# Two-layer encoder trunk: normalised input kept as bf16 rows and transposed by the DMA crossbar on load

**Profile.** How to read it: one execution, slowest core, us unless ns; L and a number is a source line. 1 busy time by engine, 2 the same in 40 slices (tenths; PEclk the granted TensorE clock), 3 DMA queues, 4 the chain that set the end, 5 groups by cost and what they waited for, 6 DMA issues and landing times.

```text
span 5141.8 us, 99078 instructions; the slowest of 8 cores (5123.1 to 5141.8 us)
## 1 busy us (share of the span) xinstructions
PE 4950.6 (96%) x35352; PEld 2840.5 (55%) x35352; DVE 2628.2 (51%) x6834; ACT 1670.9 (32%) x4196; POOL 73.6 (1%) x145
## 2 busy tenths in 40 slices
PE   3999989999999999999989999999999999999999
PEld 2666645666656666544445555556666666664444
DVE  3567636677763111366663444567776712123444
ACT  1344324444443111122222333354444421111111
POOL 0000000000000000000000000000000000000000
PEclk7999999999999999999999999999999999999999
DMA  8778781222244545655567776611111332225554
GB/s 184 178 180 194 163 204 52 71 75 65 67 129 134 137 123 139 204 188 197 204 213 178 152 165 149 179 51 37 40 44 43 135 115 93 93 93 193 195 193 152
DMA packets 222707, 694.23 MB, mean 135 GB/s; under 512 B 24282, under 2 KB 159066, under 8 KB 176398
## 3 DMA queue, kind: packets, MB, share of 16 engines
q1 hardware_dynamic: 180990, 331.84, 23.1%
q0 software_dynamic: 14160, 146.85, 12.9%
q10 hardware_dynamic: 27072, 209.20, 11.5%
HBM read 572.45 MB, written 262.21 MB: 162 GB/s over the span
## 4 chain that ended last, share of the span: by engine, by line
PE 85%; DVE 5%; DMA 5%; issue 3%; ACT 1%; SPq 1%; DVEq 0%; ACTq 0%; POOLq 0%
PE bk L427 50%; PE bk L1334 12%; PE bk L1077 9%; PE bk L1234 4%; PE bk L670 4%; DMA ud<-arena 3%; DVE arena L1283 1%; PE bk L459 1%; DVE arena L462 1%; PE bk L986 1%; DVE arena L448 1%; PE bk L988 1%; PE bk L938 1%; PE bk L918 1%; PE bk L1050 1%
## 5 line engine op out<-in xcount | busy, mean ns | idle before, releaser
L427 PE MATMUL bk<-arena 128*128 128x384 bf16 x16896 | 2848.4, 328 | 26.5 <-DMA arena<-hTd 11.9
L427 PEld LDWEIGHTS bk<-arena 128*128 128x128 bf16 x16896 | 1642.2, 98 | 1119.8 <-issue 71.1
L1334 PE MATMUL bk<-arena 128*128 128x512 bf16 x4224 | 927.9, 381 | 7.9 <-DMA arena<-wb 7.9
L1334 PEld LDWEIGHTS bk<-arena 128*128 128x128 bf16 x4224 | 412.1, 98 | 495.9 <-issue 15.9
L1077 PE MATMUL bk<-arena 128*128 128x512 bf16 (+1 forms) x2176 | 491.6, 379 | 0.0
L1344 ACT ACTIVATE arena<-bk 128x512 bf16<-128x512 f32 x264 | 157.7, 597 | 763.9 <-DVE arena L1340 763.9
L866 DVE TENSOR_TENSOR arena<-bk,arena 128x384 bf16<-128x384 f32 x704 | 351.4, 548 | 84.9 <-PE bk L427 81.4
L1238 DVE TENSOR_TENSOR arena<-bk,arena 128x384 bf16<-128x384 f32 x176 | 98.1, 558 | 549.0 <-PE bk L1234 549.0
L1077 PEld LDWEIGHTS bk<-arena 128*128 128x128 bf16 (+1 forms) x2176 | 208.3, 99 | 228.5 <-issue 4.5
L1036 ACT ACTIVATE arena<-bk,st 128x128 bf16<-128x128 f32 (+1 forms) x544 | 239.3, 456 | 190.5 <-DVE st L1028 156.0
L1340 DVE TENSOR_TENSOR arena<-bk,arena 128x512 f32<-128x512 f32 x264 | 181.7, 688 | 205.1 <-PE bk L1334 204.2
(11 more groups left out here) (91 smaller groups left out, 3752.3 us busy)
## 6 DMA issues: line engine op xcount, KB each, us to landing
arena<-hTd SPq DMA_DIRECT2D x54, 1536.0 KB, 8.8
arena<-xin ACTq DMA_DIRECT2D x66, 1024.0 KB, 7.4
wb<-wall POOLq DMA_DIRECT2D x64, 1024.0 KB, 10.8
arena<-wb POOLq DMA_DIRECT2D x64, 1024.0 KB, 8.7
arena<-ud SPq DMA_DIRECT2D x320, 195.5 KB, 5.0
hTd<-arena ACTq DMA_DIRECT2D x22, 1536.0 KB, 12.1
ymd<-arena SPq DMA_DIRECT2D x44, 768.0 KB, 3.9
arena<-ymd SPq DMA_DIRECT2D x22, 1536.0 KB, 9.4
```

The costliest lines, as they stand in the source:

```text
L427: r = e.matmul(bank[b][:, :NT], lhsT=wv[:, kc, cc * 128:(cc + 1) * 128], rhs=hTb[hb][:, kc, :], start=(kc == 0), stop=(kc == 15))
L1334: r = e.matmul(bank[b][:], lhsT=ymv[z][:, kc, s * 128:(s + 1) * 128], rhs=wv[kc // 8][:, kc % 8, :], start=(kc == 0), stop=(kc == 15))
```

**Old kernel.**

| what | value |
|---|---|
| time, median of 3 runs | 5175.68 us (5143.65 to 5457.18) |
| the profiled execution's own time | 5143.34 us |
| its span on the slowest core | 5141.8 us (cores 5123.1 to 5141.8) |
| TensorE busy | 4950.6 us, 96% of the span |
| VectorE busy | 2628.2 us, 51% |
| ScalarE busy | 1670.9 us, 32% |
| chain that ended last | TensorE 85%, VectorE 5%, DMA 5%, issue 3% |
| HBM read and written | 572.45 MB, 262.21 MB |

**Task.**

```python
h = rms_norm(x, norm_pre)                      # the normalised input
z = h @ w_in                                   # 2048 -> 7168 columns
a, a_gate, g_conv, q, k, v, g_ret = split(z)
c = silu(layer_norm(dwconv31(a * sigmoid(a_gate)))) @ w_pw
o = group_norm(retention(rotary(q), rotary(k), v))
y = concat(silu(g_conv) * c, silu(g_ret) * o) @ w_out
x = x + rms_norm(y, norm_post)
```

**Patch.** h is written as bf16 rows (`hrow`, tokens in order) and the loads use `dma_start_transpose`, which gives the transposed tile. `norm_pre` comes broadcast over 128 partitions (`npreb`) and is multiplied in when the row is scaled, in one VectorE operation over f32 operands. In phase 1 of layer 0 the rows also go from SBUF straight into the next tile's `hTb`, one block of 128 tokens at a time, issued on SyncE. The first tile of layer 0 keeps its transposes on TensorE and is kept transposed in `hT0d`. Input blocks of phase 1 are loaded two ahead, into two alternating slots, the third block of the first tile from a buffer of its own. In phase 2 the last load of h is issued at the end of the tile before. The output slabs of layer 1 take slots 6 to 9 and 0 to 3 in place of 6, 7 and 0 to 5, the residual inputs of layer 1 use slots 10, 4 and 5, the step that makes a residual comes one tick later, and the last residual of the kernel is computed and stored in four parts.

```diff
-                   [(1, 24 + i, i) for i in range(6)] + [(1, 30 + i, (6, 7, 0, 1, 2, 3, 4, 5)[i]) for i in range(8)]):
+                   [(1, 24 + i, i) for i in range(6)] + [(1, 30 + i, (6, 7, 8, 9, 0, 1, 2, 3)[i]) for i in range(8)]):
...
+    npreb = din("npreb", [2, 128, D])
     wb = dint("wb", [2, NSLAB, 128, SLABW], BF16)
     x1 = dint("x1", [NTOK, D], F32)
-    hTd = dint("hTd", [2, NTILE, 128, 16 * NT], BF16)
+    hT0d = dint("hT0d", [128, 16 * NT], BF16)
+    hrow = dint("hrow", [2, NTOK, D], BF16)
...
 
-        def load_h(l, n, hb, eng="sp"):
-            S.add(eng, lambda e: [e.dma_start(out=v16(HT0 + 12288 * hb, 16 * NT), in_=hTd[l, n])],
-                  reads=[("hTd", l, n)], writes=khT(hb), dma_sem=f"hl{hb}", ndma=1)
-
-        def store_h(l, n, hb):
-            S.add("act", lambda e: [e.dma_start(out=hTd[l, n], in_=v16(HT0 + 12288 * hb, 16 * NT))],
-                  reads=khT(hb), writes=[("hTd", l, n)], dma_sem=f"hs{hb}", ndma=1)
+        def load_h(l, n, hb):
+            if l == 0 and n == 0:
+                S.add("sp", lambda e: [e.dma_start(out=v16(HTO[hb], 16 * NT), in_=hT0d)],
+                      reads=[("hT0d",)], writes=khT(hb), dma_sem=f"hl{hb}", ndma=1)
+                return
+            S.add("sp", lambda e: [e.dma_start_transpose(out=hTb[hb], in_=hrow[l, n * NT:(n + 1) * NT, :])],
+                  reads=[("hr", l, n, s) for s in range(NSUB)], writes=khT(hb), dma_sem=f"hl{hb}", ndma=1)
+
+        def store_row(l, n, s, src, ks, sem):
+            r0 = n * NT + s * 128
+            S.add("act", lambda e: [e.dma_start(out=hrow[l, r0:r0 + 128, :], in_=src)], reads=ks,
+                  writes=[("hr", l, n, s)], dma_sem=sem, ndma=1)
...
-        xb0 = [v32(8192 * i, D) for i in range(3)]
         hm0 = [v16(8192 * 3 + 4096 * i, D) for i in range(2)]
-
-        def kxb0(i):
-            return gran(8192 * i, 8192)
+        nprb = v32(8192 * 2, D)
+        kNPR = gran(8192 * 2, 8192)
+
+        def xo(g):
+            return X_CF + 4096 if g == 2 else 8192 * (g if g < 2 else (g - 3) % 2)
+
+        def kxb0(g):
+            return gran(xo(g), 8192)
 
         def khm0(i):
...
-        def load_x0(n, s):
-            r0 = n * NT + s * 128
-            return S.add("act", lambda e: [e.dma_start(out=xb0[s], in_=xin[r0:r0 + 128, :])],
-                         writes=kxb0(s), dma_sem=f"x{s}", ndma=1)
+        def load_x0(g):
+            return S.add("act", lambda e: [e.dma_start(out=v32(xo(g), D), in_=xin[128 * g:128 * g + 128, :])],
+                         writes=kxb0(g), dma_sem=f"x{g % 4}", ndma=1)
...
         def stage_a0(n, hb):
-            rr = [None] * NSUB
...
-            def tr(k, hf):
-                a_tr(0, k, hm0[k % 2], khm0(k % 2), hf, hb)
-            stats(0)
...
-            tr(0, 0)
-            scale(1)
-            yield
-            tr(0, 1)
-            load(1)
-            yield
-            tr(1, 0)
...
-            tr(2, 0)
-            yield
-            tr(2, 1)
-            yield
-            store_h(0, n, hb)
+            for k in range(NSUB):
+                g = 3 * n + k
+                z = g % 2
+                ss = st[:, A_SS + k:A_SS + k + 1]
+                S.add("act", lambda e, g=g, z=z, ss=ss: e.activation(out=hm0[z], in_=v32(xo(g), D), func=AF.Square,
+                                                                     accum_out=ss),
+                      reads=kxb0(g), writes=khm0(z) + [("stS", k)])
+                r, kr = rms_small(ss, [("stS", k)], k)
+                yield
+                S.add("dve", lambda e, g=g, z=z, r=r: e.scalar_tensor_tensor(
+                    out=hm0[z], in0=v32(xo(g), D), scalar=r, in1=nprb, op0=ALU.mult, op1=ALU.mult),
+                    reads=kxb0(g) + kr + kNPR, writes=khm0(z))
+                yield
+                if g + 2 < 3 * NTILE:
+                    load_x0(g + 2)
+                store_row(0, n, k, hm0[z], khm0(z), f"hs{z}")
+                yield
+                S.add("sp", lambda e, k=k, z=z: [e.dma_start_transpose(out=hTb[hb][:, :, k * 128:(k + 1) * 128],
+                                                                       in_=hm0[z])],
+                      reads=khm0(z), writes=khTs(hb, k), dma_sem=f"ht{z}", ndma=1)
+                yield
...
                     a_tr(0, s, hm[s], kh[s], half, hb)
-            store_h(0, 0, hb)
+            S.add("act", lambda e: [e.dma_start(out=hT0d, in_=v16(HTO[hb], 16 * NT))],
+                  reads=khT(hb), writes=[("hT0d",)], dma_sem="hs0", ndma=1)
...
-                        if gi == (10 if n == 0 else 2) and (l == 1 or T.last):
+                        if gi == (6 if n == 0 else 2) and (l == 1 or T.last):
                             if T.last:
                                 load_h(l, 0, hn)
                             else:
-                                load_h(l, n + 1, hn, "act" if n == 0 else "sp")
+                                load_h(l, n + 1, hn)
...
                         if l == 0 and n == 0 and gi in (1, 2, 3):
-                            load_x0(1, gi - 1)
+                            if gi < 3:
+                                load_x0(2 + gi)
+                            else:
+                                S.add("act", lambda e: [e.dma_start(out=nprb, in_=npreb[0])], writes=kNPR,
+                                      dma_sem="npr", ndma=1)
                             if gi == 3:
                                 chains.append(sa)
...
-                hn = hnext()
+                hn = hnext() if not T.last else hlast
...
-                        if p == 0 and w == 0:
-                            load_h(l, 0 if T.last else n + 1, hn)
+                        if p == 0 and w == 0 and not T.last:
+                            load_h(l, n + 1, hn)
...
+                        if n == NTILE - 2 and p == 3 and w == 1:
+                            hlast = hnext()
+                            load_h(l, 0, hlast)
+                            load_on(l, 0)
...
-        xs4 = (10, 8, 9)
-        xb4 = [v32(8192 * i, D) for i in xs4]
+        xs4l = ((10, 8, 9), (10, 4, 5))
...
-        def resid(l, n, s, ti, hb):
+        def resid(l, n, s, ti, npo):
             kt_ = gran(O_TB + 8192 * ti, 8192)
             ks = [("ssq", s, cg) for cg in range(4)]
             z = 3
+            if not (n + 1 == NTILE and l == 0):
+                yield
             S.add("dve", lambda e: e.tensor_reduce(out=st[:, E_SS + s:E_SS + s + 1],
...
                 return
-            i = s
-            khm = gran(O_HTM + 4096 * i, 4096)
-            r2, kr2 = a_stats(tb[ti], kt_, hm4[i], khm, s)
-            yield
-            a_scale(tb[ti], kt_, hm4[i], khm, r2, kr2)
-            yield
-            yield
-            if not (n == NTILE - 2 and s == NSUB - 1):
-                yield
-            a_tr(1, s, hm4[i], khm, 0, hb)
-            yield
-            a_tr(1, s, hm4[i], khm, 1, hb)
-            if s == NSUB - 1:
-                yield
-                store_h(1, n, hb)
+            khm = gran(O_HTM + 4096 * s, 4096)
+            ss = st[:, A_SS + s:A_SS + s + 1]
+            S.add("act", lambda e: e.activation(out=hm4[s], in_=tb[ti], func=AF.Square, accum_out=ss),
+                  reads=kt_, writes=khm + [("stS", s)])
+            yield
+            r2, kr2 = rms_small(ss, [("stS", s)], s)
+            yield
+            S.add("dve", lambda e: e.scalar_tensor_tensor(out=hm4[s], in0=tb[ti], scalar=r2, in1=v32(npo, D),
+                                                          op0=ALU.mult, op1=ALU.mult),
+                  reads=kt_ + kr2 + gran(npo, 8192), writes=khm)
+            yield
+            store_row(1, n, s, hm4[s], khm, f"hs{s}")
 
         def phase4(l):
-            for s in range(8, 12):
+            for s in xs4l[l] + (11,):
                 released[s] = False
             for s in range(NSUB):
                 load_x4(l, 0, s)
-            hb = None
+            npo = hcur = None
+            if l == 0:
+                hcur = hnext()
+                npo = HTO[1 - hcur]
+                S.add("sp", lambda e: [e.dma_start(out=v32(npo, D), in_=npreb[1])], writes=gran(npo, 8192),
+                      dma_sem="npr", ndma=1)
             for n, T in enumerate(tiles):
                 z = n % 2
-                if l == 0:
-                    hb = hnext()
...
-                    if gi == 8 and T.last and l == 0:
-                        hcur = hnext()
+                    if gi == 3 and T.last and l == 0:
                         load_h(1, 0, hcur)
...
-                        chains.append(resid(l, n, s, ti, hb))
+                        chains.append(resid(l, n, s, ti, npo))
```

More of the change, by code:

```diff
@@ L295, in kws @@
             return gran(8192 * i, 8192)
-        hTb = [v16(HT0 + 12288 * i, 16 * NT).rearrange("p (k t) -> p k t", k=16) for i in range(2)]
+        HTO = [HT0, HT0 + 12288]
+        hTb = [v16(o, 16 * NT).rearrange("p (k t) -> p k t", k=16) for o in HTO]
         def khT(i):
-            return gran(HT0 + 12288 * i, 12288)
```

(73 more changed lines are left out.)

**Estimate beforehand.** The prediction took TensorE to bound the kernel (4950.6 of 5141.8 us). Savings of 78.8 + 35.7 + 11.9 + 7.9 = 134 us gave 5143 - 134 = 5009 us; about 10 us of added waits made it 5020 us, range 4960 to 5200.

**Effect.** The edit cost 3.0% of the run time.

| | before | after |
|---|---|---|
| time, median of 3 runs | 5175.68 us | 5311.65 us (5311.50 to 5316.79) |
| ratio after / before | | 1.0298, 95% interval 1.0221 to 1.0375 |
| span of the slowest core of the profiled execution | 5141.8 us | 5315.2 us |

The account below looks back on a forecast made before the run.

Parts of the forecast that it names:

- What TensorE no longer does: TensorE's stream, whole kernel: all 128x128 transposes but the first tile's 48 go, 1008 of 1056, saving 78.8 us.
- the 35.7 us of waits for VectorE's scaling: TensorE's waits for VectorE's scaling before a transpose, from 2000 us on: forecast to go, saving 35.7 us.
- the 7.9 us forecast for the slabs: TensorE's wait for the output slabs: forecast to be met by earlier loads and the other slots, saving 7.9 us.
- The blocks queue on SyncE in front of the 320 conv loads, which can delay some: SyncE's queue: transposing blocks can delay some conv loads (5.0 us each); about 10 us added for such waits.
- up to twice as slow still fits: Second phase, first v group: a transposing load up to twice as slow as a plain one (8.8 us) still fits.
- The slack of a load, 3 x 16 x 0.328 = 15.7 us: Second phase: the first v group comes three 16-matmul groups after the load's issue, 15.7 us plus some retention work.
- The rival I priced, 40 us loads that stall phase 2: 20 second-phase tiles each wait some 20 us, 400 us in all, time about 5410 us; slower by over 2%: 0.17.
- The start-up, counted as no gain: Start-up, holding most of TensorE's other 74 us of scaling waits: expected to stay limited by its transfers, none counted.
- The wait for a stage's first input, 11.9 us counted as met: TensorE's wait for the first input of a stage: forecast to be met by earlier loads and other slots, saving 11.9 us.

**Why the prediction was wrong.**

The prediction was 5020 us, faster by over 2%; the kernel takes 5311.65 us, 3% more. Most of the loss lies in phase 1 of layer 0, 888 us against 730. Its main cause: the transposes of the next tile's h, in blocks of 128 tokens, were put into SyncE's in-order queue behind the conv stores (the convolution's input is stored to HBM and loaded back), and TensorE waits there for the next tile's h, 203 to 255 us a core in ten waits. With plain transfers of about equal issue time in place of the crossbar blocks (h then not transposed), moving each block ahead of the conv store, with no instruction added or removed, cut these waits from 183 to 195 us to 78 to 102, the phase from 860 to 783 us and the time from 5196.0 to 5124.07 us.

The second cause is the crossbar transfer (`dma_start_transpose`) itself, in the same queue: with every crossbar transfer replaced by a plain one of the same bytes at the same place the time was 5196.3 us, 115 us less than with the crossbar. Of the 158 us by which phase 1 of layer 0 grew, the order is 77 (860 to 783 us), the crossbar against plain transfers of equal issue time 28 (888 to 860), and 53 stay open (783 to 730). Over the whole kernel the crossbar costs more than the order, since it also lengthens phase 1 of layer 1 (656 us, 621.5 with plain loads, 611 before). The two together, 115 + 72 = 187 us, are more than the whole loss of about 154 (5311.65 - 5311.65 / 1.0298), for the change also gains elsewhere. The order was not changed with the crossbar itself in place.

Point by point:

- **What TensorE no longer does.** Right. Phase 4 of layer 0 fell by 68 us; its 528 transposes at 82.6 / 1056 us each are 41 us, and with the 35.7 us of waits for VectorE's scaling 77 were to be had. Phase 4 of layer 1 fell by 7 of the 7.9 us forecast for the slabs.
- **"The blocks queue on SyncE in front of the 320 conv loads, which can delay some"; 10 us added.** This is the step that failed: in place of 10 us TensorE waited 203 to 255 us. The step asked which conv load waits for a block, and not which block waits for a conv store. The order in the program is store, wait for its landing, four loads, block; the third store of a tile lands late in the kernel before too (11.9 us on average until its loads). Before, only a later convolution depended on it; after, the next tile's first matmul did. Phase 1 of layer 0 grew by 158 us net. And the sum priced a crossbar transfer by its landing alone ("up to twice as slow still fits", which held: 12.1 us against 8.8); what it holds of SyncE while it is issued, 4.6 us in the median for a block and up to 65 us for a load on the same core, had no term in it, and with plain transfers in its place the kernel took 115 us less.
- **The slack of a load, 3 x 16 x 0.328 = 15.7 us.** Too large by a factor of two: matmuls overlap, so their mean duration is not their pace. 2848.4 us / 16896 is 0.169 us, and the slack was 8.1 us plus the retention work. It did not matter: loads landing in 12.1 us let phase 2 stay at 861 us (868 before) in layer 0 and 869 (864) in layer 1.
- **The rival I priced, 40 us loads that stall phase 2.** It did not occur there. One slow load did stall a phase: issued beside slab loads in the last tile of phase 1, layer 1, it held SyncE for 65.33 us and the conv store behind it let TensorE wait 57.4 us. That phase grew by 45 us; with plain loads it was 621.5 us, 10 above before.
- **The start-up, counted as no gain.** It lost: the first tile, from its first matmul to that of the second, takes 112 us in the median where it took 100. The first of the ten waits lies there, 46 to 62 us long, and it is still 50 to 57 with plain pieces sent ahead of the conv store.
- **The wait for a stage's first input, 11.9 us counted as met.** It is gone, but a new one of 19.3 us stands at the second tile of layer 1: its load of h, which was on ScalarE's queue before, now stands behind conv stores on SyncE (the last of them issued at 2811.48 us and followed by its loads at 2830.20).

What stays open: 53 us of phase 1, layer 0 (783 with plain pieces sent first, against 730), though 480 transposes, 38 us, had left TensorE. By tiles, the first takes 115 us in place of 100, the second 66.5 in place of 62, the seven after it about 61.6 each in place of 56.9, and the last two together 132, as before (131). Moving the row stores from ScalarE to GpSimd as well changed nothing (774 to 787 us, against 772 to 794). With TensorE doing the blocks as before, but with the new rows and scaling, the phase took 797 us. So a part of it lies in the new schedule of rows and scaling. Which part was not isolated; nor was it shown why a crossbar block costs 28 us more over the phase than plain pieces that hold SyncE equally long, or why single loads through the crossbar hold SyncE for 38 to 73 us.

**What to carry to other kernels.**

Work moved from a compute engine to a DMA joins the program order of the engine that issues it. Before moving it, list what stands ahead of it in that queue, with the wait for each landing, and ask who waits for the new transfer: here a matmul was tied to a store that nobody had waited for. A round trip (store, wait, load) on a queue is a good neighbour only for transfers that nobody needs soon; send the urgent transfer first. And take the pace of a pipelined engine from busy time divided by count, not from the mean duration.

**What was not expected of the hardware.**

- A crossbar transfer holds the issuing engine: on core 4, 3.9 us at least and 4.6 us in the median for a 512 KB block, 5.7 at least and 8.7 in the median for a load of 1.57 MB, up to 65 us beside slab loads; a plain block of the same bytes takes 0.6 us in the median to issue, a plain load 0.4. From issue to landing a load of 1.57 MB takes 12.1 us in the median, 130 GB/s, and plain 7.8 us, 201 GB/s. The Trainium skill, page "DMA: Bandwidth & Descriptors", section "Latency and other measured facts", gives 261 GB/s as an effective rate of DMA transposes with a non-contiguous middle dimension; no run here shows that rate.
- The kernel has 611,563 DMA packets with crossbar transfers and 304,955 with plain ones at the same places.
- After each of the ten waits of core 4 TensorE comes back at the lower clock: a granted clock of 0.50 over the first 2.5 us. The first matmuls of the tile of 325 us after its wait of 19.46 us (L435, weight loads 0.32 us apart on the engine's own row):

```profile
325.40 9.93 PE L435 MATMUL bk<-arena 128*128 128x384 bf16 x48 [19.46 <-DMA arena<-arena]
325.68 0.15 PEld L435 LDWEIGHTS bk<-arena 128*128 128x128 bf16 x1 [0.17 <-issue]
326.00 0.15 PEld L435 LDWEIGHTS bk<-arena 128*128 128x128 bf16 x1 [0.17 <-issue]
```

  In the kernel before, the same matmuls at the full clock:

```profile
357.86 20.96 PE L427 MATMUL bk<-arena 128*128 128x384 bf16 x128
```

  There 48 of them take 48 x 20.96 / 128 = 7.9 us. After the ten waits the first 48 take 9.0 to 10.8 us, so each wait costs 1 to 3 us more than its length, and the granted clock of the phase is 0.86, between the two levels of 1.2 and 2.4 GHz.
- Moving a transfer's issue to an idle engine did not help: with the row stores on GpSimd in place of ScalarE the phase stayed at 774 to 787 us, against 772 to 794. The Trainium skill, page "DMA: Bandwidth & Descriptors", section "Issuing engines are not separate DMA queues", says that transfers run on the same 16 DMA engines whichever engine starts them, and that spreading them saves only the issuer's time; this agrees with it: on core 0, 43.9 us of ScalarE's waits for its own issues were gone and nothing was gained.
